# A fused forward pass of ten stages: longer chains of square additions, and a re-ordered sparse attention

**Trace summary.** How to read it: one execution, slowest core, us unless ns; L and a number is a source line. 1 busy time by engine, 2 the same in 40 slices (tenths; PEclk the granted TensorE clock), 3 DMA queues, 4 the chain that set the end, 5 groups by cost and what they waited for, 6 DMA issues and landing times.

```text
span 1803.7 us, 36070 instructions
## 1 busy us (share of the span) xinstructions
PE 1756.5 (97%) x14312; PEld 1698.3 (94%) x14312; DVE 1291.0 (72%) x1846; ACT 988.4 (55%) x1469; POOL 501.1 (28%) x504
## 2 busy tenths in 40 slices
PE   5999999999999999999999999999999999999998
PEld 4999999979999999999979999988999999689998
DVE  6787878889777577778966554797666646566665
ACT  4555566574544565446566444676544444854443
POOL 1222200061222232221133211293122184632221
PEclk9999999999999999999999999999999998999999
DMA  9878744628577647676825455422555554135551
GB/s 397 347 275 302 301 164 170 261 107 322 204 267 279 256 176 298 251 279 245 314 94 168 183 185 186 164 94 100 181 186 186 186 179 148 47 119 186 186 186 70
DMA packets 51927, 371.85 MB, mean 206 GB/s; under 512 B 5952, under 2 KB 6208, under 8 KB 6912
## 3 DMA queue, kind: packets, MB, share of 16 engines
q1 hardware_dynamic: 42432, 303.05, 45.8%
q0 software_dynamic: 9408, 67.64, 9.6%
HBM read 368.69 MB, written 1.05 MB: 205 GB/s over the span
## 4 chain that ended last, share of the span: by engine, by line
PE 81%; DVE 8%; ACT 4%; issue 3%; POOL 2%; DMA 2%; SPq 0%; POOLq 0%; DVEq 0%; ACTq 0%
PE gu L867 40%; PE acc L874 8%; PE acc L875 8%; PE acc L876 7%; PE gu L1439 2%; PE gu L874 2%; PE gu L876 2%; PE gu L875 2%; DVE w_lo L2190 2%; DVE mring L2205 2%; PE gu L1271 2%; DMA mring<-in_mods 1%; PE acc L1408 1%; ACT w_hi L1646 1%; POOL arena L830 1%
## 5 line engine op out<-in xcount | busy, mean ns | idle before, releaser
L2190 DVE TENSOR_TENSOR w_lo<-ring,w_hi 128x2048 fp32r<-128x2048 f32 x243 | 565.8, 2331 | 230.8 <-ACT w_hi L1646 230.7
L1646 ACT ACTIVATE w_hi<-ring 128x2048 fp32r<-128x2048 f32 x243 | 463.0, 1907 | 49.9 <-PE acc L876 45.4
L729 POOL TENSOR_TENSOR arena<-arena,rstd 128x512 f32<-128x512 f32 x132 | 210.7, 1596 | 812.1 <-ACT arena L1680 773.2
L867 PE MATMUL gu<-Hs_hi,w_hi 128*128 128x258 f32 (+1 forms) x2080 | 419.3, 283 | 0.7 <-DVE Hs_lo L2251 0.6
L867 PE MATMUL gu<-Hs_lo,w_hi 128*128 128x258 f32 (+1 forms) x2080 | 416.2, 282 | 0.0
L867 PE MATMUL gu<-Hs_hi,w_lo 128*128 128x258 f32 (+1 forms) x2080 | 415.7, 281 | 0.0
L867 PEld LDWEIGHTS gu<-Hs_hi,w_hi 128*128 128x128 f32 x2080 | 320.2, 189 | 1.6 <-DVE Hs_lo L2251 0.8
L867 PEld LDWEIGHTS gu<-Hs_hi,w_lo 128*128 128x128 f32 x2080 | 320.3, 189 | 0.0
L867 PEld LDWEIGHTS gu<-Hs_lo,w_hi 128*128 128x128 f32 x2080 | 320.0, 189 | 0.0
L875 PE MATMUL acc<-hid_lo,w_hi 128*128 128x256 f32 x1056 | 297.8, 282 | 0.0
L874 PE MATMUL acc<-hid_hi,w_hi 128*128 128x256 f32 x1056 | 296.4, 281 | 0.8 <-DVE hid_lo L2377 0.8
(11 more groups left out here) (423 smaller groups left out, 3095.2 us busy)
## 6 DMA issues: line engine op xcount, KB each, us to landing
ring<-in_weights SPq DMA_DIRECT2D x276, 1024.0 KB, 4.8
mring<-in_mods POOLq DMA_DIRECT2D x64, 1024.0 KB, 5.7
mring<-in_mods SPq DMA_DIRECT2D x8, 1024.0 KB, 8.9
con<-in_constants SPq DMA_DIRECT2D x1, 1152.0 KB, 14.6
X<-in_x SPq DMA_DIRECT2D x1, 1024.0 KB, 11.7
out<-X SPq DMA_DIRECT2D x1, 1024.0 KB, 3.9
cact<-in_c SPq DMA_DIRECT2D x1, 512.0 KB, 3.3
arena<-arena POOLq DMA_DIRECT2D x4, 128.0 KB, 2.3
```

The source lines that it names most:

```text
L729: pool.tensor_tensor(both, both, row.unsqueeze(1).to_broadcast([P, 2, L]), ALU.mult).then_inc(scaled_ready, 1)
L867: ins = mm(dst, part, x_lo if i == 1 else x_hi, start=start and i == 0, stop=stop and i == 2, skip_group_check=True)
L1646: act.activation(w_hi[buffer_of(n0, s)][:, :], ring[:, n % RING, :], ACT.Copy).then_inc(hi_ready, 1)
L2190: dve.tensor_tensor(w_lo[b][:, :], ring[:, n % RING, :], w_hi[b][:, :].bitcast(F32), ALU.subtract).then_inc(split_ready, 1)
```

**Timings so far.**

| | before |
|---|---|
| median of 3 runs | 1803.81 us (1802.97 to 1804.19) |
| the profiled execution's own time | 1805.45 us |
| its span | 1803.7 us |
| TensorE busy | 1756.5 us, 97% of the span |
| VectorE, ScalarE, GpSimd busy | 72%, 55%, 28% |
| chain of work that ended last | TensorE 81%, VectorE 8%, ScalarE 4% |
| low part of a weight slot on VectorE (L2190) | 243 times, mean 2331 ns |
| scaling by the row of inverse roots on GpSimd (L729) | 132 times, mean 1596 ns |

**Reference program.**

```python
def rmsnorm(x, g):
    xf = x.astype(jnp.float32)
    y = xf * lax.rsqrt(jnp.mean(xf * xf, axis=-1, keepdims=True) + RMS_EPS)
    return (y * g.astype(jnp.float32)).astype(x.dtype)

def nsa_attention(h, w_in, ..., w_out):
    q, kc, vc, ks, vs, kw, vw, gl = jnp.split(h @ w_in, splits, axis=-1)
    ...
        p_c = masked_softmax(s_c, cmp_end[None, :] <= pos[:, None])
        o_c = jnp.einsum("bgrtn,bgnd->bgrtd", p_c.astype(v_cmp.dtype), v_cmp)
        ...
        o_s = jnp.einsum("bgrtm,bgtmd->bgrtd", p_s.astype(v_g.dtype), ...)
        ...
        o_w = jnp.einsum("bgrts,bgsd->bgrtd", p_w.astype(vwb.dtype), vwb)
        return gt[..., 0:1] * o_c + gt[..., 1:2] * o_s + gt[..., 2:3] * o_w
    ...
    return o @ w_out
```

**Modification.** At every feed-forward and mixer entry GpSimd adds all eight squared tiles (seven additions in place of five or four), and TensorE sums one tile. In the sparse attention half of each copy of the transposed probabilities moves from ScalarE to VectorE. The high and low parts of output slot 14 are made in two halves during the attention, and the first four of its eight steps are issued in the pipeline's last iterations. The transposes of the compressed branch's probabilities move into the projection of slot 13, into other PSUM banks, and their copy goes ahead of the values of slot 13. One set of reciprocals goes ahead of the compressed key's norm.

```diff
@@ -258,6 +258,8 @@
         Pb_moba = [pairs_of(9800, 2)[:, b] for b in range(2)] + Pb_h
         HEAD_START = 2
         NSA_START = 3
+        HALF_14 = 2
+        HIGH_14, LOW_14 = (8, 11), (10, 13)
         WOVEN = ((0, 1), (2,), (3,), (4,))
         Pb_nsa = [pairs_of(0, 2)[:, b] for b in range(2)] + Pb_h
         O_hi = rounded("O_hi", 2048, KD, L)
@@ -443,6 +445,7 @@
         p_ready = sem("p_ready")
         t_done = sem("t_done")
         pt_ready = sem("pt_ready")
+        pt_odd = sem("pt_odd")
         o_done = sem("o_done")
         v_done = sem("v_done")
         s_done = sem("s_done")
@@ -509,8 +512,8 @@
         SPLIT_NSA = (0, 1, 2, 3, 6, 7, 10, 11, 12, 13, 14, 15, 16, 17)
         HEAD_ORDER = (2, 3, 1, 0, 4, 5)
 
-        FFN_ADDS = 5
-        ADDED = 4
+        FFN_ADDS = KD - 1
+        ADDED = KD - 1
         BARE_NORMS = ("ssm", "moba", "nsa")
 
         def hidden_tile(s):
@@ -1180,6 +1183,8 @@
                         pe.wait_ge(p_ready, base["u"] + t + 1)
                         if t >= 1:
                             pe.wait_ge(pt_ready, base["u"] + t)
+                            if units[t]["cmp"] is not None:
+                                pe.wait_ge(pt_odd, t)
                         for e, _ in both:
                             pb = Pb[t % PBUF][:, e, :]
                             for c in range(0, TRI, P):
@@ -1192,7 +1197,10 @@
                             pe.wait_ge(pair_free, state["free"])
                         if t == 0 and a["cmp"] is not None:
                             pe.wait_ge(cmp_ready, 1)
+                            pe.wait_ge(pair_free, state["free"])
                         pe.wait_ge(pt_ready, base["u"] + t + 1)
+                        if a["cmp"] is not None:
+                            pe.wait_ge(pt_odd, t + 1)
                         tile, cmp = a["tile"], a["cmp"]
                         pairs = 1 if cmp is None else 2
                         if a["first"] and tile % pairs == 0 and tile + pairs > 4:
@@ -1500,6 +1508,18 @@
                         rows = slice(k % 2 * HD, (k % 2 + 1) * HD)
                         ins = mm(bank[rows, 0:L], z[:, k, :], w, start=(k < 2), stop=(k >= 14), skip_group_check=True)
                     ins.then_inc(slot_done, 2)
+
+                def turn_shares():
+
+                    pe.wait_ge(vcmp_ready, 1)
+                    pe.wait_ge(pair_free, state["free"])
+                    pe.wait_ge(cmp_shared, 1)
+                    for g in range(4):
+                        bank = misc if g >= 2 else up[:, (state["free"] - 1) % 2, :]
+                        for tt in range(2):
+                            ins = pe.transpose(bank[:, (2 * (g % 2) + tt) * P:(2 * (g % 2) + tt + 1) * P],
+                                               pc[:, tt, g * P:(g + 1) * P], ident)
+                    ins.then_inc(cmp_turned, 1)
 
                 def turn_compressed(s, c):
 
@@ -1572,18 +1592,20 @@
                 ins.then_inc(cmp_scored, 1)
                 project(12, values=True, within={2: lambda: spread(4), 4: lambda: head_sums(5),
                                                  6: lambda: first_scores(0), 7: lambda: spread(5)})
-                project(13, values=True, within={2: lambda: first_scores(1), 6: lambda: first_scores(2)})
-                pe.wait_ge(vcmp_ready, 1)
-                pe.wait_ge(pair_free, state["free"])
-                pe.wait_ge(cmp_shared, 1)
-                for g in range(4):
-                    for tt in range(2):
-                        ins = pe.transpose(up[:, g // 2, ((g % 2) * 2 + tt) * P:((g % 2) * 2 + tt + 1) * P],
-                                           pc[:, tt, g * P:(g + 1) * P], ident)
-                ins.then_inc(cmp_turned, 1)
-                attention(units, UNITS["nsa"], Pb_nsa, NSA_START)
-                state["split"] = s0 + SPLIT_NSA.index(14)
-                project_parts(n0, 14, O_hi, O_lo)
+                project(13, values=True, within={2: lambda: first_scores(1),
+                                                 6: lambda: (first_scores(2), turn_shares())})
+                def weave(step):
+
+                    if step == 0:
+                        pe.wait_ge(half_split, len(HALVED) + HALF_14)
+                    state["h"] += 1
+                    pe.wait_ge(h_ready, state["h"])
+                    project_tile(n0, 14, 14, step, O_hi, O_lo)
+
+                attention(units, UNITS["nsa"], Pb_nsa, NSA_START, weave)
+                state["split"] = s0 + SPLIT_NSA.index(14) + 1
+                pe.wait_ge(split_ready, state["split"])
+                project_parts(n0, 14, O_hi, O_lo, done=LAG + 1, ahead=1)
 
             pe.wait_ge(setup_done, 4)
             ffn("ffn0")
@@ -1863,11 +1885,22 @@
                         act.wait_ge(t_done, base["u"] + t + 1)
                         if t >= 2:
                             act.wait_ge(o_done, base["u"] + t - 1)
-                        act.activation(PT[:, t % 2, :, :], acc[:, 2:4, 0:TRI], ACT.Copy).then_inc(pt_ready, 1)
+                        if out is None:
+                            act.activation(PT[:, t % 2, :, :], acc[:, 2:4, 0:TRI], ACT.Copy).then_inc(pt_ready, 1)
+                        else:
+                            act.activation(PT[:, t % 2, 0, :], acc[:, 2, 0:TRI], ACT.Copy).then_inc(pt_ready, 1)
                     if u < n:
                         raise_scores(u, base, Pb, negated=out is not None)
-                    if u >= n and out is not None:
-                        high(out, 14 + u - n, done=out + 12 + u - n)
+                    if out is not None and u in HIGH_14:
+                        half = HIGH_14.index(u)
+                        cols = slice(half * HALF, (half + 1) * HALF)
+                        if half == 0:
+                            act.wait_ge(slot_done, out + 12)
+                            act.wait_ge(slot_landed[(out + 14) % RING], 16 * ((out + 14) // RING + 1))
+                        act.activation(w_hi[buffer_of(out, 14)][:, cols], ring[:, (out + 14) % RING, cols],
+                                       ACT.Copy).then_inc(hi_ready if half else half_hi, 1)
+                    if out is not None and n <= u < n + 2:
+                        high(out, 15 + u - n, done=out + 13 + u - n)
                     t = u - LAG - 3
                     if out is None and t >= 0 and (t + 1) % per == 0:
                         high_out(t // per)
@@ -2119,10 +2152,11 @@
                 values(n0 + 12, 0)
                 raise_scores(0, UNITS["nsa"], Pb_nsa, negated=True)
                 raise_scores(1, UNITS["nsa"], Pb_nsa, negated=True)
+                act.wait_ge(cmp_turned, 1)
+                for a, bank in enumerate((up[:, (state["free"] - 1) % 2, :], misc)):
+                    ins = act.activation(PC[:, 2 * a:2 * a + 2, :].rearrange("p g t -> p (g t)"), bank, ACT.Copy)
+                ins.then_inc(cmp_ready, 1)
                 values(n0 + 13, L)
-                act.wait_ge(cmp_turned, 1)
-                act.activation(PC.rearrange("p g t -> p (g t)"), up[:, :, :].rearrange("p a t -> p (a t)"),
-                               ACT.Copy).then_inc(cmp_ready, 1)
                 raise_scores(2, UNITS["nsa"], Pb_nsa, negated=True)
                 attention(pairs_nsa(), UNITS["nsa"], Pb_nsa, out=n0, started=NSA_START)
                 split(17)
@@ -2646,12 +2680,27 @@
                     if u < n:
                         a = units[u]
                         mask(a, u, base, Pb)
+                    if out is not None and LAG <= u < n + LAG:
+                        t = u - LAG
+                        dve.wait_ge(t_done, base["u"] + t + 1)
+                        if t >= 2:
+                            dve.wait_ge(o_done, base["u"] + t - 1)
+                        dve.tensor_copy(PT[:, t % 2, 1, :], acc[:, 3, 0:TRI]).then_inc(pt_odd, 1)
                     if 1 <= u <= n:
                         normalise(units[u - 1], u - 1, base)
                     if u >= LAG + 2:
                         take(u - LAG - 2)
-                    if n <= u < n + 3 and out is not None:
-                        low(out, 14 + u - n, nth=SPLIT_NSA.index(14 + u - n))
+                    if out is not None and u in LOW_14:
+                        half, b = LOW_14.index(u), buffer_of(out, 14)
+                        cols = slice(half * HALF, (half + 1) * HALF)
+                        if half == 0:
+                            dve.wait_ge(half_hi, len(HALVED) + HALF_14)
+                        else:
+                            dve.wait_ge(hi_ready, state["split"] + SPLIT_NSA.index(14) + 1)
+                        dve.tensor_tensor(w_lo[b][:, cols], ring[:, (out + 14) % RING, cols], w_hi[b][:, cols].bitcast(F32),
+                                          ALU.subtract).then_inc(split_ready if half else half_split, 1)
+                    if out is not None and n <= u < n + 2:
+                        low(out, 15 + u - n, nth=SPLIT_NSA.index(15 + u - n))
 
```

(2 more changed lines are left out.)

**Estimate beforehand.** TensorE, 97% busy, was taken to bound nearly the whole span. From 1803.8 us, +1 us for the additions and -4 us for the sparse attention gave about 1801 us, stated as 1800.5; range 1793 to 1808.

**Effect.** About level: a run takes 0.41% more time than it did.

The changed kernel is slower: 1811.73 us (median of 5 runs, 1809.45 to 1812.53) against 1804.02 us before (median of 5, 1802.97 to 1804.61), a ratio of 1.0041 with a 95% interval of 1.0030 to 1.0052. The profiled execution of the changed kernel took 1809.45 us, with a span of 1807.3 us; its mean granted clock was 0.995, as in the profiled execution before.

What follows compares the result with a forecast made beforehand.

Steps and rivals of the forecast that it cites:

- The mechanism of the additions: At stage entries: the seventh GpSimd addition is held by VectorE's first low part and slips in before the second; +1 us together.
- The mis-sized term: At stage entries: the seventh addition comes about 0.7 us after the time at which TensorE's sums started before the change.
- The sparse attention: Sparse attention's re-ordering: transposes' gap, most of the widened roots' wait and waits at the end go; together -4 us.
- The 1.1 us wait for ScalarE's widened roots: In the sparse attention: most of TensorE's 1.1 us wait for these roots goes.
- the 1.0 us gap ahead of the transposes: In the sparse attention: the transposes' 1.0 us gap on TensorE goes.
- The woven slot: At the sparse attention's end: fills waits such as the 1.8 us on ScalarE's copies; counted as 1.7 us.
- VectorE's half of the last two copies: At the sparse attention's end: stands behind VectorE's low parts of 15 and 16, so the gain there was counted as 1.7 us.
- the shared copy: In the sparse attention's steady rhythm: already bound by TensorE, so sharing the copy gives nothing.
- strongest way to slower: At six entries: GpSimd does not get between VectorE's two low parts, seventh addition 2 us later; 1811 us; slower had 0.22.

**Why the prediction was wrong.**

**The main cause.** The kernel became 7.7 us slower (1811.73 us against 1804.02 us) because the sums of squares now wait for a seventh GpSimd addition that VectorE's low part holds back: 11.9 us of new waits at seven of eight stage entries. With the seven additions alone the kernel took 1814.07 us against 1802.77 us, +11.3 us. With the re-ordered sparse attention alone it took 1799.85 us, -2.9 us.

**The mechanism of the additions was right, its size was not.** The prediction said that the seventh addition would be held by the first of two low parts of weights that VectorE makes, and slip in between them. It did: at the entry of the third feed-forward stage the last two additions took 3.75 us instead of 1.6 us, and the pair of low parts 5.55 us instead of 4.48 us. The mis-sized term is the delay. The prediction put it at about 0.7 us behind the time at which the sums started, and counted a gain of 0.2 us at each of five feed-forward entries and a loss of 2 us at the mixers' three, for which it gave no working: +1 us together. TensorE's waits measured 2.0 to 2.3 us at five entries, 0.7 and 0.8 us at two, and nothing at the last. The figure of 0.7 us came from the entry of the last feed-forward stage, where VectorE began its low parts 2.6 us before the sums; it came true at the two entries like it. At the five others VectorE began 1.0 to 1.3 us before the sums. There the second and third feed-forward stages fell back by 1.6 and 1.4 us, and the mixers' three by 3.3 us together. Over eight entries the additions cost 6.2 us before any change of the clock, not 1 us.

The prediction also left out what the additions do to VectorE. In the kernel before, VectorE had the low part ready 0.1 us before TensorE wanted it at the third stage's entry, so both links were close to the limit. With seven additions another 0.9 us was lost just ahead of the sums, mostly at two mixers, in waits for VectorE.

**The clock was left out.** TensorE idled 2.0 us at each of the first two mixers' entries and then ran 3.4 us at 1.2 GHz, which cost 1.5 and 1.2 us more within the next 100 matmuls. The prediction had no term for it. With the idle time filled by matmuls of zeros both stretches stayed at 2.4 GHz, and one appeared behind an unfilled wait of 2.3 us elsewhere. The page "TensorE: Matmul & The Clock Gate" of the Trainium skill, in its part "The HAM clock gate", states that the clock is gated by how busy TensorE has been recently; the trace agrees for these places. How many of the additions' 11.3 us are the clock's can be estimated in two ways. The profiled executions with seven additions alone and before have the same mean clock, 0.995, and their spans differ by 7.2 us (1810.9 against 1803.7 us), which leaves about 4 us. Over all executions the mean clock is 0.994 with the additions and 0.997 before; as shares of the span that are 10.9 and 5.2 us not granted, so my estimate from these is 5 to 6 us. Only 2.7 us of it are tied to the waits. Which executions spend time at the lower clock elsewhere varies (the kernel before took between 1800.06 and 1804.83 us over 21 runs), and why it was more with the additions was not tried.

**The sparse attention was right in sign, and near in size.** The prediction said -4 us; alone it measured -2.9 us (ratio 0.9985, 0.9975 to 0.9995). The 1.1 us wait for ScalarE's widened roots and the 1.0 us gap ahead of the transposes are gone. The woven slot fills part of the end, for which the prediction counted 1.7 us and the trace shows 0.9 us, and VectorE's half of the last two copies does stand behind its low parts, as was said: TensorE waits 1.29 and 0.65 us for them. In the steady rhythm the shared copy gave nothing, as was said: a unit takes 2.46 us in both traces where nothing else is in the way. But the prediction put the making of slot 14's low part in the pipeline at nothing. VectorE's two halves of it (1.52 and 1.22 us) are followed by waits of TensorE of 0.87 and 0.23 us, and 1.2 us are lost there. These shares are read from the traces; no run took the parts of the re-ordering one by one.

**The other side.** The prediction's strongest way to slower gave 1811 us, near the measured 1811.7 us, but by a mechanism that the trace does not show: GpSimd did get in between the two low parts. It was simply late already.

**Whether another order helps.** With six additions and the re-ordered attention the kernel took 1799.71 us, the same as with five and four (1799.85 us): three entries gained 0.4 us each, and the second and third feed-forward stages lost 0.6 and 0.4 us and the first two mixers 0.3 and 0.2 us to VectorE, which the added GpSimd work made late. With seven additions and VectorE waiting for them it took 1809.30 us against 1802.82 us before: 11.9 us of waits for GpSimd became 1.3 us, and 10.5 us of waits for the low part came. Against the change's 1.0041 its ratio was 1.0035 with overlapping intervals, so no gain is shown. At the five tight entries both the last addition and the low part gate TensorE at about the same moment, so making one of them later only moves the wait.

**What to carry to other kernels.**

When work moves from the bottleneck to an engine that looks idle (GpSimd was busy 28% of the span), price the last link of its chain at the moment it becomes ready, and at every place of its kind: the wait was 0 us at one entry and 2.3 us at another. Look at which engine that link shares its memory access with, in both directions, since even the sixth addition, for which nobody waited, made VectorE late by 0.55 us. A saving of 0.3 to 0.4 us on TensorE for each tile that is added elsewhere is quickly spent by one wait.

**What the runs showed of the hardware.**

- A GpSimd addition of 128x256 (about 0.8 us) that becomes ready while VectorE runs a 128x2048 subtraction from SBUF (2.29 us) ends behind it; one that is under way delays such a subtraction. The second direction I had not priced: 5.03 us for a pair with one addition in its way, 5.55 us with two, 4.48 us with none.
- Idle time of 2.0 us on TensorE is followed by 3.4 us at half the clock at the first two mixers' entries, and not behind the equally long one at the sparse attention's (2.04 us) or at the third feed-forward entry (2.03 us). A wait of 2.3 us at the second feed-forward entry was followed by such a stretch in one run and not in another. Nine matmuls of zeros in 2.13 us in place of the idle time kept the clock up at the two mixers. Three such stretches cost 1.2 to 1.7 us each.
